# Six pairs of an output-projection block moved among the last heads, and layer 0 keys weighted in ScalarE's rounding

## What was changed

Weighting: VectorE's own multiplication of the keys by their weights is gone. ScalarE multiplies while it rounds, one instruction for each head in place of one for four, and VectorE multiplies again while it subtracts, also by heads. Four tiles instead of three are prepared during the `o` blocks, and the low half comes ahead of the weight split in VectorE's order.

Heads: six of the eight pairs of the third `wo` block are issued among the heads (one after the products of the third head, three ahead of the products of the fourth, two after the third state update), where before stood eight unused matmuls, of which two stay. The block accumulates in bank 2, so the state updates of heads 1 and 3 use banks 3 and 5 in place of 2 and 3.

```diff
-KW_EARLY = 3
+KW_EARLY = 4
...
+def update_banks(hd):
+
+    return (0, 1) if hd % 2 == 0 else (3, 5)
...
             def k_round(s):
-                act.wait_ge(kwd, s + 1)
-                act.activation(kwh[:, s, :], kw[:, s, :], ACT.Copy).then_inc(kwhi, 1)
+
+                act.wait_ge(wch, 2)
+                for hd in range(HA):
+                    c = slice(P * hd, P * hd + P)
+                    m = act.activation(kwh[:, s, c], kw[:, s, c], ACT.Copy, scale=wcol[:, s, hd:hd + 1])
+                m.then_inc(kwhi, 1)
...
             def state_update(hd):

-                b, hs = 2 * (hd % 2), slice(P * hd, P * hd + P)
+                (b, b_s), hs = update_banks(hd), slice(P * hd, P * hd + P)
                 pe.wait_ge(*((cupd, 2 * (hd - 1)) if hd >= 2 else (pd, 2 * HA)))
+                if hd == 1:
+                    pe.wait_ge(hnd, 2 * (HA - 1))
...
+            def wo_part(j, ks):
+
+                hi, lo = blocks(AT["wo", j], P)
+                for k in ks:
+                    pe.wait_ge(x_lo[1], k + 1)
+                    m = wide(psum[:, j % 4, :], hi[:, k, :], lo[:, k, :], xb, k, 0, k == 0, k == KD - 1)
+                return m
+
             head_scores(0)
             head_scores(1)
             pe.wait_ge(ktm_ev, 3)
             for hd in range(HA):
                 if hd == HA - 1:
-                    unused(2, 4)
+                    wo_part(2, range(1, 4))
                 head_products(hd)
                 if hd == HA - 1:
                     state_update(0)
                 if hd == HA - 2:
-                    unused(2, 4)
+                    pe.wait_ge(w_lo, split_ready(AT["wo", 2]))
+                    wo_part(2, range(0, 1))
+                    unused(3, 2)
                 if hd:
                     head_transpose(hd - 1)
                 if hd + 2 < HA:
                     head_scores(hd + 2)
             state_update(1)
             state_update(2)
+            wo_part(2, range(4, 6))
             head_transpose(HA - 1)
             state_update(3)
...
             for j in range(N_WO):

-                if j in (0, 2):
-                    pe.wait_ge(cupd, 2 * HA - 2 + j)
-                group(G_WO + j, AT["wo", j], xb, 1 if j == 0 else None, 0)
+                if j == 0:
+                    pe.wait_ge(cupd, 2 * HA - 2)
+                if j == 3:
+                    pe.wait_ge(cupd, 2 * HA)
+                if j == 2:
+                    wo_part(2, range(6, KD)).then_inc(used, 1)
+                else:
+                    group(G_WO + j, AT["wo", j], xb, 1 if j == 0 else None, 0)
...
-            def weigh_k(s):
-                dve.tensor_tensor(heads(kw[:, s, :]), heads(kw[:, s, :]), wcol[:, s, :].unsqueeze(2).to_broadcast([P, HA, P]), ALU.mult)\
-                    .then_inc(kwd, 1)
-
             def weigh_low(s):
                 dve.wait_ge(kwhi, s + 1)
-                dve.tensor_tensor(kwl[:, s, :], kw[:, s, :], kwh[:, s, :].bitcast(F32), ALU.subtract).then_inc(kwlo, 1)
+                for hd in range(HA):
+                    c = slice(P * hd, P * hd + P)
+                    m = dve.scalar_tensor_tensor(kwl[:, s, c], kw[:, s, c], wcol[:, s, hd:hd + 1], kwh[:, s, c].bitcast(F32), ALU.mult,
+                                                 ALU.subtract)
+                m.then_inc(kwlo, 1)
...
             for j in range(N_O):
                 if j == 3:
                     weights_of_k()
-                if j >= N_O - KW_EARLY:
-                    weigh_k(j - N_O + KW_EARLY)
                 leave_o(j)
-                split_to(up_to(AT["o", j] + AHEAD))
                 if j > N_O - KW_EARLY:
                     weigh_low(j - N_O + KW_EARLY - 1)
+                split_to(up_to(AT["o", j] + AHEAD))
             weigh_low(KW_EARLY - 1)
             local_rows()
```

More of the change, by code:

```diff
@@ L1028, in state_update @@
             def state_update(hd):
-                b, hs = 2 * (hd % 2), slice(P * hd, P * hd + P)
+                (b, b_s), hs = update_banks(hd), slice(P * hd, P * hd + P)
                 pe.wait_ge(*((cupd, 2 * (hd - 1)) if hd >= 2 else (pd, 2 * HA)))
+                if hd == 1:
+                    pe.wait_ge(hnd, 2 * (HA - 1))
                 pe.matmul(psum[:, b, 0:DV + 1], ktm[0:HT, 0, hs], vt[0:HT, 0, hd, :], start=True, stop=False)
                 pe.matmul(psum[:, b, 0:DV + 1], ktm[0:HT, 1, hs], vt[0:HT, 1, hd, :], start=False, stop=True)
-                pe.matmul(psum[:, b + 1, 0:DV + 1], kts[0:HT, hs], vt[0:HT, 1, hd, :], start=True, stop=True).then_inc(updd, 1)
+                pe.matmul(psum[:, b_s, 0:DV + 1], kts[0:HT, hs], vt[0:HT, 1, hd, :], start=True, stop=True).then_inc(updd, 1)
             def head_transpose(hd):
@@ L1504, in _ @@
             for s in range(PRE_T):
-                if s + KW_EARLY < PRE_T:
-                    weigh_k(s + KW_EARLY)
                 split_to(up_to(AT["xm", s] + AHEAD))
@@ L1565, in head_state @@
                 for n, c in ((0, cp), (1, cs)):
-                    dve.scalar_tensor_tensor(c[:, hd, :], c[:, hd, :], dec[:, hd, n:n + 1], psum[:, 2 * (hd % 2) + n, 0:DV + 1], ALU.mult, ALU.add)\
+                    dve.scalar_tensor_tensor(c[:, hd, :], c[:, hd, :], dec[:, hd, n:n + 1], psum[:, update_banks(hd)[n], 0:DV + 1], ALU.mult, ALU.add)\
                         .then_inc(cupd, 1)
```

## The computation

```python
def mlstm_chunk(state, q, k, v, logi, logf):
    ...
    qk = jnp.einsum('bhtd,bhsd->bhts', qf, kf) * w
    num = jnp.einsum('bhts,bhse->bhte', qk, vf) + s_in[..., None] * jnp.einsum('bhtd,bhde->bhte', qf, c)
    den = jnp.sum(qk, axis=-1) + s_in * jnp.einsum('bhtd,bhd->bht', qf, n)
    h = num / jnp.maximum(jnp.abs(den), jnp.exp(-m_t))[..., None]
    m_new = m_t[..., -1]
    wl = jnp.exp(b[..., -1:] - b + logi - m_new[..., None])
    decay = jnp.exp(b[..., -1] + m - m_new)
    c_new = decay[..., None, None] * c + jnp.einsum('bhs,bhsd,bhse->bhde', wl, kf, vf)
    n_new = decay[..., None] * n + jnp.einsum('bhs,bhsd->bhd', wl, kf)
    return (c_new, n_new, m_new), h

def mlstm_out(h, o, g_head, w_out):
    B, H, S, _ = h.shape
    hn = h * lax.rsqrt(jnp.mean(h * h, axis=-1, keepdims=True) + EPS)
    hn = hn.transpose(0, 2, 1, 3).reshape(B, S, A_V) * g_head.astype(jnp.float32)
    return (jax.nn.sigmoid(o.astype(jnp.float32)) * hn).astype(o.dtype) @ w_out
```

## The kernel as it stood

| | |
|---|---|
| median of 3 runs | 617.13 us (614.88 to 617.77) |
| the profiled execution's own time | 615.76 us |
| span of the profiled core (slowest of 8) | 614.0 us |
| spans of the cores | 609.7 to 614.0 us |
| TensorE busy | 588.6 us (96%) |
| VectorE busy | 443.2 us (72%) |
| ScalarE busy | 360.4 us (59%) |
| GpSimd busy | 71.6 us (12%) |
| chain that ended last | TensorE 82%, VectorE 8%, issue 4% |
| mean granted TensorE clock | 0.996 (profiled core) to 1.000 |

### Its profile

How to read it: one execution, slowest core, us unless ns; L and a number is a source line. 1 busy time by engine, 2 the same in 40 slices (tenths; PEclk the granted TensorE clock), 3 DMA queues, 4 the chain that set the end, 5 groups by cost and what they waited for, 6 DMA issues and landing times.

```text
span 614.0 us, 10494 instructions; the slowest of 8 cores (609.7 to 614.0 us)
## 1 busy us (share of the span) xinstructions
PE 588.6 (96%) x3997; PEld 530.3 (86%) x3997; DVE 443.2 (72%) x846; ACT 360.4 (59%) x681; POOL 71.6 (12%) x82
## 2 busy tenths in 40 slices
PE   1999999999999899999999999999999999999996
PEld 1999988887887699999999999988869999999663
DVE  3853698824436787898888777787748899999573
ACT  3467456344334366776666455656756877777563
POOL 0040000500001331000000012324404200000000
PEclk9999999999999999999999999999989999999999
DMA  8992248432440058998777566775416789993361
GB/s 233 323 330 93 69 116 240 124 115 91 138 124 15 0 148 187 299 327 243 209 211 222 172 202 179 231 226 168 129 35 181 230 260 309 338 327 137 138 241 38
DMA packets 31626, 113.57 MB, mean 185 GB/s; under 512 B 3560, under 2 KB 4024, under 8 KB 31576
## 3 DMA queue, kind: packets, MB, share of 16 engines
q1 hardware_dynamic: 31432, 112.37, 59.9%
q10 hardware_dynamic: 144, 0.53, 0.3%
HBM read 110.78 MB, written 2.33 MB: 184 GB/s over the span
## 4 chain that ended last, share of the span: by engine, by line
PE 82%; DVE 8%; issue 4%; POOL 2%; DMA 2%; ACT 2%; SPq 0%; POOLq 0%; ACTq 0%; DVEq 0%
PE psum L882 33%; PE psum L883 15%; PE psum L829 7%; PE psum L830 7%; PE psum L831 7%; DVE ring_lo L1311 3%; PE psum L1101 2%; PE psum L1103 2%; PE psum L1102 2%; PE psum L1110 2%; DMA raw<-in_weights 1%; DMA raw<-in_xm 1%; PE psum L1047 1%; POOL rope_a L794 1%; POOL probs_b L362 1%
## 5 line engine op out<-in xcount | busy, mean ns | idle before, releaser
L882 PE MATMUL psum<-xa,ring_hi 128*128 128x448 f32 (+1 forms) x864 | 245.5, 360 | 1.4 <-DVE q_t L1408 0.8
L883 PE MATMUL psum<-xa,ring_lo 128*128 128x224 f32 (+1 forms) x864 | 214.8, 249 | 0.0
L882 PEld LDWEIGHTS psum<-xa,ring_hi 128*128 128x128 f32 x864 | 162.2, 188 | 8.9 <-DVE ring_lo L1311 1.3
L1311 DVE TENSOR_TENSOR ring_lo<-raw,ring_hi 128x1024 fp32r<-128x1024 f32 x108 | 132.3, 1230 | 45.9 <-ACT ring_hi L440 45.7
L883 PEld LDWEIGHTS psum<-xa,ring_lo 128*128 128x128 f32 x864 | 165.3, 191 | 0.0
L440 ACT ACTIVATE ring_hi<-raw 128x1024 fp32r<-128x1024 f32 x108 | 113.0, 1053 | 56.5 <-PE psum L831 36.3
L1311 DVE TENSOR_TENSOR ring_lo<-raw_late,ring_hi 128x1024 fp32r<-128x1024 f32 x68 | 83.0, 1229 | 6.5 <-ACT ring_hi L440 6.4
L440 ACT ACTIVATE ring_hi<-raw_late 128x1024 fp32r<-128x1024 f32 x68 | 71.3, 1056 | 10.5 <-DMA raw_late<-in_weights 5.1
L882 PE MATMUL psum<-hid_hl,ring_hi 128*128 128x448 f32 x176 | 55.6, 374 | 0.0
L883 PE MATMUL psum<-hid_hl,ring_lo 128*128 128x224 f32 x176 | 46.6, 265 | 0.0
L829 PE MATMUL psum<-wk_hi,ring_hi 128*128 128x264 f32 x112 | 33.7, 301 | 12.8 <-DVE wk_lo L1343 12.3
(11 more groups left out here) (360 smaller groups left out, 1072.4 us busy)
## 6 DMA issues: line engine op xcount, KB each, us to landing
raw<-in_weights SPq DMA_DIRECT2D x100, 512.0 KB, 4.9
raw_late<-in_weights SPq DMA_DIRECT2D x68, 512.0 KB, 5.3
raw_last<-in_weights SPq DMA_DIRECT2D x12, 512.0 KB, 8.2
x_stats<-in_x_rows SPq DMA_DIRECT2D x7, 512.0 KB, 13.7
raw<-in_xm SPq DMA_DIRECT2D x7, 512.0 KB, 5.2
raw_early<-in_weights SPq DMA_DIRECT2D x4, 512.0 KB, 14.6
raw<-in_xt SPq DMA_DIRECT2D x4, 512.0 KB, 10.3
raw_early<-in_xt SPq DMA_DIRECT2D x2, 512.0 KB, 12.3
```

What stands on the lines that cost most here:

```text
L882: pe.matmul(out[:, 0:2 * n], hi, x[:, k, :, c0:N0], start=first, stop=False)
L883: return pe.matmul(out[:, 0:n], lo, x[:, k, 0, c0:N0], start=False, stop=last)
L1311: dve.tensor_tensor(lo, x, hi.bitcast(F32), ALU.subtract).then_inc(w_lo, 1)
```

## Expected

The prediction took TensorE to set the pace where the change acts (96% busy, 82% of the chain). Its terms, -1.1 - 1.9 + 4.0 + 0.3 = +1.3 us, on 617.13 us gave 618.4 us, range 615.5 to 621.5 us.

## Timing with the edit

New time over old: 1.0044, so close to no change.

The changed kernel takes 618.11 us (median of 13 runs), the kernel before, run beside it, 615.89 us (13 runs). The ratio is 1.0044 with a 95% interval of 1.0025 to 1.0062: 2.7 us slower (0.0044 times 615.89), between 1.5 and 3.8 us. The ratio leaves out the few runs in which some cores ran long at a lower clock, and is not simply the one median over the other. The forecast was 618.4 us, but from 617.13 us, the median of the first three of the 13 runs of before; the change in time was forecast as +1.3 us.

A forecast was written before the change was run, and what follows sets the result against it.

The forecast's parts named there:

- the stand: Last head: TensorE stands until about 206.0 us for low halves GpSimd writes late for pairs 2 and 3, +4.0 us.
- the sum: Whole kernel: -1.1 - 1.9 + 4.0 + 0.3 = +1.3 us, with nothing added for a lowered clock.
- The clock: Last heads: the stand may lower TensorE's granted clock; half-pace matmuls would add 2 to 4 us; chance one in four.
- Fewer pairs later: Third output block: six pairs leave it, starting 0.31 us apart, -1.9 us; the eight removed matmuls ran where TensorE waited anyway.
- The key weighting: First weighted keys: TensorE's 1.2 us wait for the first low half vanishes, -1.1 us over the cores.
- The residual's lag: Start of gate and up blocks: VectorE is still at the residual because the third block is short, +0.3 us.

## Looking back

### Why the prediction was right on the stand, and too low on the sum

**The main cause.** Three pairs of the third output block stand in TensorE's order ahead of the last head's products, and two of them need low halves that GpSimd writes only later. TensorE stands 3.8 us for them on every core and then runs most of that head's products at half clock. The heads take 35.1 us where they took 29.1. With those two pairs moved behind the second state update, and two unused matmuls in their old place, the heads took 29.1 us again and the kernel 612.36 us, a ratio of 0.9965 to the kernel before, where the change as made has 1.0044.

**The stand, +4.0 us forecast.** Right. From GpSimd's rows the prediction read when each low half would be there, and let the rest of the last head move along. With the stand filled by twenty unused matmuls the clock stayed full, and the heads took 33.09 us, 4.0 us more than before.

**The clock, given one chance in four and left out of the sum.** This is the step that failed. The prediction said that a stand of four microseconds may also lower TensorE's granted clock, at a price of 2 to 4 us, and added nothing for it. The clock fell on all eight cores, and it cost 2.0 us, the low end of that price: the difference of 35.08 and 33.09 us in the heads with the stand idle and filled. One row of the profile of before pointed this way: TensorE's first matmuls after its 12.3 us wait came at half their later pace (264 columns 0.22 us apart, later 0.12), though the clock listed for that stretch is 1.00. That trace holds no wait between 1.7 and 10 us, so it did not give the chance of a fall after four; still, a term of this size belonged among the likely ones. With the 2.0 us the sum would have been +3.3 us. The Trainium skill, page "TensorE: Matmul & The Clock Gate", section "Part 1: The HAM clock gate (the "warmup" mystery)", says that the default state is throttled and that activity releases the throttle, with 1.2 and 2.4 GHz as the two states. The trace agrees: on the profiled core the granted clock was 1.00 up to the stand, 0.50 from about 201 us, in the stand and behind it, and 1.00 again from 208 us, when TensorE had been at work since 202.95 us.

**Fewer pairs later, -1.9 us forecast.** Right: from the output projection to the gate and up blocks 18.27 in place of 20.15 us. The prediction also held that removing unused matmuls gives nothing, as they ran where TensorE waited. That fits: with the two pairs moved, the heads held four unused matmuls instead of eight and six pairs more, and took 29.1 us as before.

**The key weighting, -1.1 us forecast.** Right in kind and about in size. The wait of 1.2 us for the first low half is gone, and with the new weighting alone the kernel took 613.65 us, 0.9986 of the kernel before (0.9972 to 1.0000). The stretch up to the first step with weighted keys was 1.0 us shorter in that run and 1.4 us in the changed kernel; the part over the old wait lies in the start of the kernel, where the cores differ by more than that from run to run.

**The residual's lag, +0.3 us forecast.** The wait is there in its forecast size, but it is not shown to reach the end: with the third block short, VectorE runs the residual back to back (2.2 us for each block, TensorE 2.5 us), and TensorE waits 0.28 us for its last output in the first gate block. The kernel with the two pairs moved has the same wait, and from there to the end it took 379.83 us in the median core, against 379.75 before. What was missed is a second wait, of 0.2 to 1.1 us on five of eight cores, some 17 us later. On the profiled core ScalarE idled 6.9 us for a weight transfer there, and TensorE 1.06 us behind it:

```profile
253.23 1.06 ACT L445 ACTIVATE ring_hi<-raw_late 128x1024 fp32r<-128x1024 f32 x1 [6.93 <-DMA raw_late<-in_weights]
```

These transfers are queued behind the stores of the heads' states. The same wait of ScalarE was 4.1 us on core 0 before, with no wait of TensorE behind it. With the two pairs moved, two cores wait there for 0.7 and 0.5 us, and one core did for 0.3 us before the change. How much of it is the later stores and how much chance of the transfers, no run here isolates. Nor do these waits account for the whole +0.8 us of the changed kernel behind its output projection: a core without the second wait took 380.9 us there too.

**The sum.** Key weighting -1.4, heads +6.0, output projection -1.9, later waits +0.8: +3.5 us by the stages, 3.4 us by the spans of the profiled runs, 2.7 us (1.5 to 3.8) by all runs. The forecast was +1.3 us, about half of the measured change; of the 2.2 us that it lacks by the stages, the clock is 2.0. That 618.4 us is so near the measured 618.11 us is luck: the sum was 1.4 us too small, and the 617.13 us to which it was added was 1.2 us above the median of all 13 runs of the kernel before. The measured 0.44% has an interval up to 0.62%, so a loss of over 0.5% deserved more than the 0.18 it was given.

### What to carry to other kernels

Before work is moved forward into an engine's idle time, list for each piece when its last input is written and by whom: TensorE, which takes its matmuls in the order of the program, stood here for the latest of them, and everything behind it stood too. Here the place between two state updates took the same pairs for nothing, though it comes only some 2.5 us after the point where TensorE got their inputs in the stand. The idle TensorE cost twice here, 4.0 us for the stand and then 2.0 us for the half clock, and filling the stand with matmuls that nobody reads gave the 2.0 us back. Where a wait of this length can't be avoided, that is worth a try; moving the two pairs was better, since it saved both.

### What else the runs showed of the hardware

- The clock also fell where TensorE had scarcely idled. With the key weighting alone, four of the eight cores had a granted clock of 0.57 to 0.70 from 184 to 188 us, at the start of the heads, with the heads 1.6 us longer there (30.7 against 29.1 us); none had it in the profile of before. It is hardly special to the new weighting, though: in 28 executions of the kernel before, run beside the experiments, 53 of 224 cores had a mean granted clock of 0.995 or less, where the lowest core of its profile had 0.996; in which stretch they lost it is not recorded. Core 2 of that run (columns as above):

```profile
180.00:184.00 4.00, 4.00 (x26) 1.00 0.40 131
184.00:186.00 2.00, 1.60 (x6) 0.71 0.00 0
186.00:188.00 2.00, 2.00 (x6) 0.50 0.00 0
```

  TensorE's only idle time there is 0.4 us. What it ran just before are the short score matmuls, some of them with 4 rows of 128; whether these are the cause no run here tests. Three cores each had this with the stand filled and with the pairs moved, one in the changed kernel. It moves single cores by 1.6 us from run to run, as much as the smaller terms of this case.
- Four ScalarE instructions of 128 columns span 1.27 us where one of 512 took 0.63 us, and VectorE's four took 1.13 us where a multiplication and a subtraction of 512 took 0.68 us each. Cutting the keys by heads doubled ScalarE's part and cost TensorE no wait, since ScalarE waited there anyway.
